# Transformer opening: order of the first loads, the first projection block in halves, transposes moved ahead, and added products on TensorE

### Which function is being tuned?

```python
D_MODEL = 1024
def rms_norm(x, gain):
    y = x * lax.rsqrt(jnp.mean(x * x, axis=-1, keepdims=True) + EPS)
    return y * gain
# layer 0
mod = jax.nn.silu(c) @ ada_w[layer] + ada_b[layer]            # (1024) @ (1024, 6144)
mod_c = jax.nn.silu(c_ctx) @ ada_w[layer] + ada_b[layer]
sh1, sc1, g1, sh2, sc2, g2 = jnp.split(mod[:, None, :], 6, axis=-1)
csh1, csc1, cg1, csh2, csc2, cg2 = jnp.split(mod_c, 6)
hx = rms_norm(x, norm1_g[layer]) * (1.0 + sc1) + sh1
hc = rms_norm(ctx, norm1_g[layer]) * (1.0 + csc1) + csh1
q, k, v = jnp.split(h @ w_in, [1024, 1280], axis=-1)          # for hx and hc; w_in is (1024, 1536)
# ... rope, windowed attention, output projection, gated convolution block;
# ... layer 1 in the same way; then the third layer with its experts
```

### Which lines change?

The context is loaded before the fourth unit instead of behind the tokens; fewer constants go with the early load, the rest with the later one. The first projection block is loaded as two halves of 1 MB, with a semaphore for the first. The tokens are normalised ahead of the modulation and the context behind its third block. Token tile 0 is transposed ahead of modulation block 3. VectorE modulates one tile ahead of the low parts. And `keep_warm` puts float32 products of 256 columns, whose results nothing reads, in front of each step on TensorE: 26, 10, 8 and 14 before the four `ada`, 4 before each `ada2`, and 12 before the first projection.

```diff
-                    ("slot", 128), ("ones", 128), ("eps6", 1), ("eps5", 1), ("item", ITEMS + 2), ("mask0", 1024),
+    for name, n in (("ident", 128), ("cos", 64), ("sin", 64), ("sel2", 2), ("eps6", 1), ("eps5", 1),
+                    ("selb", 256), ("before", 128), ("slot", 128), ("ones", 128), ("item", ITEMS + 2),
...
+            if b == Q_BLOCKS[0]:
+                stream(("qkv", b), (lambda s: ring_col(s, 256, 256), colblock(a["attn_w_in"][0], b * 512 + 256, 256)))
...
-                n = CONST["mask0"][0]
+                n = CONST["selb"][0]
...
-            early = {1: (constants,), 6: (score_masks, level_masks), 7: (gate_biases,)}
+            early = {1: (constants,), 3: (context,), 6: (score_masks, level_masks), 7: (gate_biases,)}
...
+                if n == FIRST_QKV:
+                    sp.dma_start(ring_col(slot_of[n], 0, 256), colblock(a["attn_w_in"][0], Q_BLOCKS[0] * 512, 256))\
+                        .then_inc(first_half_landed, 16)
...
+            def keep_warm(ps, n):
+                flat = cT[:, :, :].rearrange("p k v -> p (k v)")
+                for _ in range(n):
+                    mm(ps[:, 0:KC * 32], flat[:, 0:P], flat, True, True)
...
-            def ada(l, blk):
+            def ada(l, blk, idle=0):
+                ps = bank(("adap", l, blk))
+                keep_warm(ps, idle)
                 s = unit(("ada", l, blk))
...
             for blk in range(4):
-                ada(0, blk)
+                if blk == 3:
+                    await_next(xn_ready)
+                    for h in range(2):
+                        turn_input(0, h)
+                ada(0, blk, (26, 10, 8, 14)[blk])
                 if blk == 0:
                     pe.wait_ge(params_landed, 32)
-                ada2(0, blk)
-            for t in ALL:
-                first_turn(t)
+                ada2(0, blk, 4)
+            for t in range(1, NT):
+                await_next(xn_ready)
+                for h in range(2):
+                    early = [("turn", "a0", 0, 0), ("turn", "a0", 0, 1)] if (t, h) == (1, 0) else []
+                    close(turn_input(t, h, *early), ("turn", "a0", t, h))
+            keep_warm(bank(("kv", 0)), 12)
...
+            first_norms(XS, x_landed)
...
             for blk in range(3):
                 ada2(0, blk)
+            first_norms(range(XT, NT), ctx_landed)
...
+            modulate(0)
+            q_half_low(0)
+            input_low(0)
+            modulate(1)
+            for t in range(1, NT):
+                if t + 1 < NT:
+                    modulate(t + 1)
+                input_low(t)
```

More of the change, by code:

```diff
@@ L42, in _lay @@
     at = 0
-    for name, n in (("ident", 128), ("cos", 64), ("sin", 64), ("sel2", 2), ("selb", 256), ("before", 128),
-                    ("slot", 128), ("ones", 128), ("eps6", 1), ("eps5", 1), ("item", ITEMS + 2), ("mask0", 1024),
-                    ("diff", 1024)):
+    for name, n in (("ident", 128), ("cos", 64), ("sin", 64), ("sel2", 2), ("eps6", 1), ("eps5", 1),
+                    ("selb", 256), ("before", 128), ("slot", 128), ("ones", 128), ("item", ITEMS + 2),
+                    ("mask0", 1024), ("diff", 1024)):
         CONST[name] = (at, n)
@@ L413, in program @@
                 add(("turn", "a0", t, h), "dve" if h else "act")
+        FIRST_QKV = len(units)
         for b in Q_BLOCKS:
-            col_unit(("qkv", b), a["attn_w_in"][0], b * 512)
+            if b == Q_BLOCKS[0]:
+                stream(("qkv", b), (lambda s: ring_col(s, 256, 256), colblock(a["attn_w_in"][0], b * 512 + 256, 256)))
+            else:
+                col_unit(("qkv", b), a["attn_w_in"][0], b * 512)
         for t in ALL:
@@ L736, in program @@
         cols_landed, params_landed, x_landed = sem("cols_landed"), sem("params_landed"), sem("x_landed")
-        rows_landed = sem("gate_bias_landed")
+        rows_landed, first_half_landed = sem("gate_bias_landed"), sem("first_half_landed")
         zeros_ready, silu_c = sem("zeros_ready"), sem("silu_c_ready")
@@ L980, in tokens, with context @@
                 sp.dma_start(xr[:, 0:XT, :], a["x"][0].rearrange("(t p) d -> p t d", p=P)).then_inc(x_landed, 16)
+            def context():
                 sp.dma_start(xr[:, XT:NT, :], a["ctx"][0].rearrange("(t p) d -> p t d", p=P)).then_inc(ctx_landed, 16)
             def constants():
-                n = CONST["mask0"][0]
+                n = CONST["selb"][0]
                 sp.dma_start(const[:, 0:n], a["const"][:, 0:n]).then_inc(params_landed, 16)
@@ L1063, in mm @@
                 return pe.matmul(o, l, r, start=start, stop=stop)
-            def ada(l, blk):
+            def keep_warm(ps, n):
[5 more added lines that the diff above has]
+                keep_warm(ps, idle)
                 s = unit(("ada", l, blk))
-                ps = bank(("adap", l, blk))
                 for k in range(KC):
@@ L1072, in ada, with ada2 @@
                 release(m)
-            def ada2(l, blk):
+            def ada2(l, blk, idle=0):
+                if idle:
+                    keep_warm(bank(("adat", l, blk)), idle)
                 await_next(modp_ready)
@@ L1082, in ada2 @@
                     close(m, key)
+                if (l, blk) == (0, 4):
+                    pe.wait_ge(mask0_landed, 16)
                 for row, v in gate_slots(l, blk):
@@ L1215, in _, with turn_input @@
             await_next(silu_c)
-            def first_turn(t):
-                turn("a0", (t,), lambda t: xn4[:, t, :], lambda t: await_next(xn_ready))
-            for blk in range(4):
-                ada(0, blk)
+            def turn_input(t, h, *ends):
+                ps = bank(("turn", "a0", t, h))
+                for i in range(4):
+                    k = 4 * h + i
+                    m = pe.transpose(ps[:, i * P:(i + 1) * P], xn4[:, t, k * P:(k + 1) * P], ident)
+                    if i < len(ends):
+                        close(m, ends[i])
+                return m
+            for blk in range(4):
+                if blk == 3:
[3 more added lines that the diff above has]
+                ada(0, blk, (26, 10, 8, 14)[blk])
                 if blk == 0:
                     pe.wait_ge(params_landed, 32)
-                ada2(0, blk)
-            for t in ALL:
-                first_turn(t)
+                ada2(0, blk, 4)
[5 more added lines that the diff above has]
+            keep_warm(bank(("kv", 0)), 12)
             def q_half(j):
                 key, z = Q_HALVES[j]
-                s = unit(key)
+                s = unit(key) if j else slot_of[unit_no[key]]
                 hi, lo = qw_high[j % 3], hw_low[:, s, :, 256 * z:256 * z + 256]
@@ L1931, in _ @@
             std(1, 1)
+            for blk in range(3):
+                ada(0, blk)
             std(2, 1)
             std(3, 1)
-            for blk in range(4):
-                ada(0, blk)
+            ada(0, 3)
             def q_half_high(j):
@@ L1940, in q_half_high @@
                 s, count = landed[unit_no[key]]
-                act.wait_ge(unit_landed[s], count)
+                if j:
+                    act.wait_ge(unit_landed[s], count)
+                else:
+                    act.wait_ge(first_half_landed, 16)
                 if j == 2:
@@ L2612, in _, with first_norms @@
                   stat[:, 160:168].unsqueeze(1).broadcast_to((P, 2, 8)), ALU.subtract), lb_ready)
[L2613 to L2620, removed]
+            def first_norms(tiles, tokens_landed):
+                dve.wait_ge(tokens_landed, 16)
+                for t in tiles:
+                    do(dve.tensor_tensor_reduce(out=xn4[:, t, :], in0=xr[:, t, :], in1=xr[:, t, :], scale=1.0,
+                                                scalar=0.0, op0=ALU.mult, op1=ALU.add, accum_out=stat[:, t:t + 1]),
+                       ss_ready)
+                for t in tiles:
+                    await_next(std_ready)
+                    do(dve.reciprocal(stat[:, t:t + 1], stat[:, t:t + 1]))
+                    do(dve.tensor_scalar(xn4[:, t, :], xr[:, t, :], stat[:, t:t + 1], None, ALU.mult), xn_ready)
+            first_norms(XS, x_landed)
             dve.wait_ge(cols_landed, 16)
@@ L2656, in _, with modulate, input_low @@
             coefs(0, 0)
-            for t in ALL:
+            def modulate(t):
                 v = 0 if t < XT else 1
-                tok = slice(t * P, (t + 1) * P)
                 ps = take(("turn", "a0", t, 1))
                 for k in range(4, 8):
-                    do(dve.tensor_scalar(hT[:, k, tok], ps[:, (k - 4) * P:(k - 3) * P], coef[:, 0, 0, k, v:v + 1],
-                                         modT[:, 0, k, v:v + 1], ALU.mult, ALU.add), F if k == 7 else dve_step)
+                    do(dve.tensor_scalar(hT[:, k, t * P:(t + 1) * P], ps[:, (k - 4) * P:(k - 3) * P],
+                                         coef[:, 0, 0, k, v:v + 1], modT[:, 0, k, v:v + 1], ALU.mult, ALU.add),
+                       F if k == 7 else dve_step)
                 signal(mod_ready)
-                if t == 0:
```

(5 more changed lines are left out.)

### What does the profiler show before the change?

One profiled execution on the slowest core, in us unless ns is written; L12 is line 12 of the kernel. 1 busy time (PEld: TensorE's weight loads), 2 busy tenths in 40 slices (PEclk: granted clock), 3 DMA queues, 4 the chain that ended last, 5 costly groups with the idle time before them and its releaser, 6 DMA issues.

```text
span 2419.7 us, 32446 instructions
## 1 busy us (share of the span) xinstructions
PE 2285.1 (94%) x13390; PEld 1518.7 (63%) x13390; DVE 962.9 (40%) x1594; ACT 760.4 (31%) x1123; POOL 69.4 (3%) x60
## 2 busy tenths in 40 slices
PE   6999899999999999999999899999999999999997
PEld 4944687788888899899898785333333333333332
DVE  4478543444343448666645665111111111111112
ACT  4366442333234433355445751111111111111101
POOL 0000000000000135000000000000000000000000
PEclk8999999999999999999999998999999999999999
DMA  9288135332222331345463259999999999999996
GB/s 349 70 282 241 35 122 194 120 105 105 87 105 70 105 105 36 103 142 186 180 242 115 70 159 382 403 428 428 429 428 429 427 428 429 428 429 428 428 428 290
DMA packets 142483, 603.14 MB, mean 249 GB/s; under 512 B 6720, under 2 KB 52032, under 8 KB 117664
## 3 DMA queue, kind: packets, MB, share of 16 engines
q1 hardware_dynamic: 142368, 601.52, 63.6%
HBM read 600.44 MB, written 1.05 MB: 249 GB/s over the span
## 4 chain that ended last, share of the span: by engine, by line
PE 76%; DMA 12%; ACT 5%; DVE 5%; issue 1%; POOL 0%; SPq 0%; DVEq 0%; ACTq 0%; POOLq 0%
PE bank L1063 74%; DMA arena<-in_w_up 5%; DMA ring<-in_w_up 5%; DMA ring<-in_ada_w 1%; PE bank L1292 1%; ACT arena L2409 1%; ACT w_high L2249 0%; DVE hw_low L2817 0%; ACT arena L2318 0%; ACT wide_p L2306 0%; PE bank L1713 0%; POOL arena L940 0%; DVE arena L2753 0%; DMA ring<-in_ffn_w_up 0%; ACT hw_high L2086 0%
## 5 line engine op out<-in xcount | busy, mean ns | idle before, releaser
L1063 PE MATMUL bank<-arena 128*64 128x512 f32 (+7 forms) x2256 | 440.8, 510 | 38.3 <-ACTq L801 21.7
L1063 PE MATMUL bank<-hT_high,w_split 128*128 128x512 f32 (+1 forms) x1408 | 346.0, 337 | 3.5 <-DVE hT_low L2480 3.5
L1063 PEld LDWEIGHTS bank<-arena 128*64 128x64 f32 (+2 forms) x2256 | 173.1, 155 | 275.1 <-issue 200.3
L1063 PE MATMUL bank<-ring,arena 128*64 128x512 f32 x1152 | 259.8, 599 | 19.2 <-ACT arena L2409 11.8
L1063 PEld LDWEIGHTS bank<-hT_high,w_split 128*128 128x128 f32 x1408 | 242.1, 190 | 35.1 <-issue 3.9
L3193 DVE TENSOR_SCALAR arena<-bank 128x512 f32<-128x512 f32 x32 | 22.1, 692 | 542.6 <-PE bank L1063 542.4
L1063 PE MATMUL bank<-hT_low,w_split 128*128 128x512 f32 (+1 forms) x704 | 236.6, 336 | 0.0
L1063 PEld LDWEIGHTS bank<-ring,arena 128*64 128x64 f32 x1152 | 81.8, 138 | 183.3 <-issue 160.1
L1063 PE MATMUL bank<-freed_w,arena 128*64 128x512 f32 x768 | 170.3, 595 | 6.0 <-ACT arena L2409 5.5
L1063 PEld LDWEIGHTS bank<-hT_low,w_split 128*128 128x128 f32 x704 | 133.7, 190 | 13.6 <-issue 0.2
L1063 PEld LDWEIGHTS bank<-freed_w,arena 128*64 128x64 f32 x768 | 53.4, 137 | 115.9 <-issue 104.2
(11 more groups left out here) (430 smaller groups left out, 4015.3 us busy)
## 6 DMA issues: line engine op xcount, KB each, us to landing
ring<-in_ada_w SPq DMA_DIRECT2D x24, 2048.0 KB, 8.3
ring<-in_w_gate SPq DMA_DIRECT2D x24, 2048.0 KB, 24.4
arena<-in_w_up SPq DMA_DIRECT2D x24, 2048.0 KB, 27.4
ring<-in_w_down SPq DMA_DIRECT2D x24, 2048.0 KB, 28.9
arena<-in_w_down SPq DMA_DIRECT2D x24, 2048.0 KB, 28.0
ring<-in_w_up SPq DMA_DIRECT2D x24, 2048.0 KB, 25.9
arena<-in_w_gate SPq DMA_DIRECT2D x24, 2048.0 KB, 25.1
ring<-in_ffn_w_up SPq DMA_DIRECT2D x42, 1024.0 KB, 7.7
```

The lines of the kernel that those rows point to most:

```text
L1063: return pe.matmul(o, l, r, start=start, stop=stop)
```

### How long did it take before?

| what | value |
|---|---|
| time, median of 3 runs (lowest to highest) | 2422.33 us (2421.73 to 2423.0) |
| the profiled execution's own time, and its span | 2421.89 us, 2419.7 us |
| PE busy / DVE busy / ACT busy, share of the span | 94% / 40% / 31% |
| share of the chain that ended last: PE, DMA, ACT, DVE | 76%, 12%, 5%, 5% |
| granted TensorE clock, 20 to 30 us / 30 to 40 us / 60 to 70 us | 0.52 / 0.63 / 1.00 |
| DMA share and rate, 20 to 30 us | 1.05, 387 GB/s |
| landing of the first modulation block (first product on it) | 14.36 us |
| first product of the first projection | 46.59 us |

### What was expected?

Loads at 387 GB/s and half-clocked TensorE bound the opening before; the longer queue would start the last tile near 65.6 us against 57.87, about 1 us got back: +7 us, 2429.5 us, range 2415 to 2433.

### Did it help?

Change in run time: +0.49%.

| | before | after |
|---|---|---|
| time, median of 6 runs each | 2422.7 us | 2435.12 us (2432.51 to 2438.28) |
| ratio to before, 95% interval | | 1.0049 (1.0036 to 1.0062) |
| profiled execution: its own time, its span | 2421.89, 2419.7 us | 2432.89, 2430.6 us |
| PE / DVE / ACT busy, share of the span | 94% / 40% / 31% | 95% / 40% / 31% |
| granted clock, 20 to 30 / 30 to 40 us | 0.52 / 0.63 | 1.00 / 1.00 |

The account below looks back on a forecast made before the run.

Parts of the forecast that it names:

- That the kernel is slower, and why: Whole kernel: added products lengthen TensorE's in-order queue, +7 us to 2429.5 us; slower by over 0.2% given 0.61.
- The queue up to the small products of block 3: TensorE's opening from 3.4 us: added products, real products and transposes end near 49.5 us, not 39.84.
- the stretch behind the small products: 24 transposes and 12 added products: first projection product near 57 us against 46.59, last tile's near 65.6 against 57.87.
- a credit of 1 us at the end: After the last tile's start: about 1 us may be got back from the full clock and denser order.
- The strongest way to the other side: Opening: added products at 0.21 us just fill gaps, gapless stretch 7 us earlier, 2415 us; faster by over 0.2% given 0.25.
- That the full clock is worth something: Modulation on TensorE: at full clock a block takes 1.92 us instead of 3.64, its small products 1.05 us.
- That the better order saves: Opening: first block lands near 11.5 us instead of 14.36, block 3 near 32; VectorE's order saves about 2 us between tiles.

### Why was the prediction right or wrong?

The main cause: the products that only keep TensorE busy stand in its queue in order, and run whether or not the weights have landed. In the changed kernel TensorE works from 3.55 to 50.34 us without a wait, and starts modulation block 3 at 45.71 us; with all 90 added products left out of it, that block starts when its weights land, at 32.21 us, and the time falls from 2435.12 to 2419.67 us. With these products alone put into the kernel before, the time rises from 2422.61 us (its median beside these runs) to 2432.84 us. So they cost about 15 us where the loads come early and 10 where they come late, and the two kernels end within 2.3 us of each other: with them the queue sets the pace, and what the rest of the change gains, 2.9 us by itself, is not seen.

**That the kernel is slower, and why: right.** The forecast was +7 us (2429.5, range 2415 to 2433) by the length of the queue. Measured was +12.4 us in the medians, 2 us outside the range. In the profiled executions it was +10.9 us; the other 1.5 us lie between executions, and no trace shows them.

**The queue up to the small products of block 3: right to 0.8 us, with some luck.** It was put at 49.5 us and ended at 50.34.
- An added product was put at 0.43 us at full clock, from two plain float32 products of 512 columns (four instructions) that took 1.98 us. That row does not give 0.43: a quarter of it is 0.50, and 0.46 if the 0.59 us of the last instruction is taken off first. Ten added products of 256 columns took 4.49 us from the first start to the next block's start, 0.45 each. The Trainium skill, page FP8 and Floating Point Precision, section TensorE Precision Notes, says that true float32 takes four passes through the array. By that rule an estimate is 4 x 256 columns at 2.4 GHz, 0.427 us, and the trace is near it: 0.45.
- The 74 of them took 35.1 us from start to start, where 31.6 and 1.7 for a cold start were allowed: 1.8 us too little. The four blocks and their small products were put at 11.9 us by the durations of their rows, but from start to start they took 10.8: 1.1 us too much. The two errors nearly cancelled.

**The step that failed is the stretch behind the small products: it was added up as TensorE's own queue, with a credit of 1 us at the end.**
- 24 transposes (2.8 us) and 12 added products (5.1 us) on top of 49.5 make 57.4 us, not the "near 57" of the forecast: 0.4 us too little. These terms were of the right size, and the first projection product came at 58.26 us.
- From there the last of the four tiles was put 8.6 us later, three times about 2.9 us of TensorE. It came 9.6 us later, at 67.82 us and not at 65.6, since the second and third tile waited for VectorE: it finished their low parts at 61.6 and 64.8 us. The chain of waits runs through VectorE from 50.45 to 61.64 us. So in this stretch TensorE's queue was not what set the end: with the 12 added products left out alone the kernel took 2436.0 us against 2435.12, though 5.1 us had been charged for them.
- "About 1 us may be got back from the full clock and denser order": 0.3 us came back up to the end of the first 384 projection products, which ended 9.6 us later than before. Behind that, 1.3 us were added up to the end of the kernel, where nothing had been put. The next 96 products met half clock at 110 to 114 us and took 1.5 us more than before, and from there the distance stayed between 9.7 and 11.3 us.

In the profiled executions the forecast of 6.7 us, 0.8 of the queue, 1.4 behind it, 0.7 of the credit and 1.3 later make the 10.9 us.

**The strongest way to the other side: did not happen.** At 0.21 us each the counts would have just filled the gaps before each landing, moved the last tile some 7 us forward and given 2415 us. The price was 0.45 us. The landings themselves were foreseen well: without the added products block 0 began on landing at 11.80 us (forecast 11.5) and block 3 at 32.21 us (32). But the time would not have followed: with the added products halved in number, which makes the queue as short as that price would have, the kernel took 2425.39 us, and the 384 projection products ended 3.8 us earlier than before, not 7.

**That the full clock is worth something: right in mechanism, small in effect.** A modulation block fell from 3.64 to 1.92 us. But where the weights set the pace, only what follows the last landing can get shorter. With half as many added products and full clock, block 3 and its small products took 3.81 us; with none, partly at half clock, 5.11. That is 1.3 us, of which 0.9 was lost again as block 3 began 0.9 us later: the small products ended at 36.9 us against 37.3.

**That the better order saves: right.** Without the added products the new order of loads and of VectorE's work ended the 384 projection products at 92.4 us instead of 95.8, and the kernel took 2419.67 us against 2422.61 (ratio 0.9983, 0.9973 to 0.9992). VectorE's order was to save about 2 us between tiles: from the first tile's first product to the last tile's it took 11.3 us before and 9.6 us in the changed kernel.

### What carries over to other kernels?

Products that only hold the clock are work in an in-order queue: give each its measured price in this data type, from start to start, and set their count by the gap that is left after the loads have been moved, not by the gap that one sees before. First ask whether the engine or the load sets the pace in that gap; where the load does, a full clock shortens only what follows the last landing (1.3 us here), while one product too many costs its whole length. Where another engine is the later one, as VectorE ahead of the projection here, added products cost nothing and gain nothing, and a sum over TensorE's queue alone puts the end too early.

### What did the runs show of the hardware?

Two windows of the kernel without added products (start and end, width, then busy us of PE, PEld, DVE, ACT and POOL, then granted clock, DMA share, GB/s):

```profile
10.00:16.00 6.00, 3.64 (x16) 0.68 (x16) 0.87 (x2) 2.31 (x4) 0.00 (x0) 1.00 0.97 349
16.00:20.00 4.00, 3.06 (x16) 2.18 (x20) 3.45 (x17) 0.16 (x1) 0.00 (x0) 1.00 1.05 386
```

- The recorded granted clock is not to be trusted ahead of its first recorded change. In the kernel without added products it is 1.00 from 10 to 28 us, and yet the first and the second modulation block took 3.64 us each, which is the half-clock price, against 1.92 us at full clock. In the changed kernel TensorE has 10 instructions of the added products in the 4 us from 3.55 us and 20 in the 4 us from 8.55 us, both with 1.00 in the record. The Trainium skill, page TensorE: Matmul & The Clock Gate, section What's actually happening, says that the idle default is the throttled state; by that rule the first block is at half clock, and its duration agrees while the record does not.
- The kernels' times scatter by several microseconds, and lows of the granted clock far from the change go with it: the stretch from about 1222 to 1404 us took 179.2 us in the profile of the kernel before and 183.1 in that of the kernel with halved products, with the same work in it. The kernel with halved products was 3.8 us ahead at the end of the first 384 projection products and 1.4 us ahead at 1221 us; behind this stretch it was 2.5 us late.
